# Moving narrow and side work in a fused two-block transformer kernel: gate columns, expert layer start and end, mixer output

### What is the reference?

```python
def hier_moe(x, wr_g, br_g, wr_e, br_e, w_gate, w_up, w_down):
    ...
    _, g_idx = lax.top_k(g_logits, 1)
    g_w = jnp.take_along_axis(g_prob, g_idx, axis=-1)[:, 0]
    ...
    top_v, top_i = lax.top_k(e_logits, MOE_TOP_K)
    e_w = jax.nn.softmax(top_v, axis=-1) * g_w[:, None]
    expert_id = g_idx * EXPERTS_PER_GROUP + top_i
    gates = jnp.einsum('nk,nke->ne', e_w, jax.nn.one_hot(expert_id, N_EXPERTS, dtype=f32))
    ...
        h = jax.nn.silu(xc @ wg) * (xc @ wu)
        h = (h.reshape(-1, N_EXPERTS, EXPERT_HIDDEN) * gc[..., None]).reshape(-1, N_EXPERTS * EXPERT_HIDDEN)
        return h @ wd
```

### What does the change do?

Six things are moved or rewritten.

- The first mixer's gate columns (`Narrow`): 48 products with the tokens stationary and 8 columns moving become 16 with the gate columns stationary (high and low side by side) and 256 tokens moving; ScalarE copies the result, and two small products with a stacked identity (`twin`) turn it and add the two parts, after the first convolution tile's projection.
- Expert layer, start: the counting products run in fp32r (3 for 5); the four groups' one-hots come ahead of the overflow one-hots and the overflow group's number (`dve_over`); GpSimd begins its low parts after `moe.group` in place of `moe.P`; 3 `busy` products for 6. The overflow gather, the gates (in two fp32r parts) and the turned one-hots stand between the weight tiles of the first pass.
- Expert layer, end: the last down projection runs one half of the columns after the other, and each half is placed once for both token halves; ScalarE copies it ahead of the next stage's splits.
- The norms behind the expert layers: sums by column half; `idle` rises from 7 to 10 and from 20 to 25 `busy` products.
- Second block's mixer: ScalarE takes the squares of the attention output; the output's transposes stand one weight tile earlier; scale and gate are one operation for each head.
- There too, the spatial gating unit's norm uses Ln and Exp for the root, and Gelu stands at one place.

```diff
...
-        self.idle = {(1, 0): 20 if chained else 7 if q == 1 else 4, (0, 0): 2}
+        self.idle = {(1, 0): 25 if chained else 10 if q == 1 else 4, (0, 0): 2}
...
+        if self.q in (1, 3):
+            self.dve_sum(dve, 1, 0)
+            self.dve_sum(dve, 0, 0)
+            self.dve_sum(dve, 1, 1)
+            self.dve_mean(dve, 1)
+            self.dve_sum(dve, 0, 1)
+            self.dve_mean(dve, 0)
+            self.dve_first(dve, 1, 0)
...
+        b = pe.open(*self.name, "T")
+        pe.wait_ge(S.vdone, *self.name, "w")
+        for k in range(8):
+            w = self.w2[:, k, :, :].rearrange("p a f -> p (a f)")
+            pe.await_T(k)
+            if k < 7:
+                pe.mm(b[0:2 * n, 0:256], w, S.hH[:, k, :], k == 0, False)
+                pe.mm(b[0:n, 0:256], w[:, 0:n], S.hL[:, k, :], False, False)
+            else:
+                pe.mm(b[0:n, 0:256], w[:, 0:n], S.hL[:, k, :], False, False)
+                ins = pe.mm(b[0:2 * n, 0:256], w, S.hH[:, k, :], False, True)
+        pe.out(ins, (*self.name, "T"))
...
+    def pe_fold(self, pe):
+        S, n = self.S, self.n
         b = pe.open(*self.name)
-        pe.wait_ge(S.vdone, *self.name, "w")
-        for t in range(2):
-            for k in range(8):
-                pe.await_T(k, t)
-                ins = pe.mm3(b[:, n * t:n * t + n], S.h_stat(k, t), (wh[:, k, :], wl[:, k, :]), k == 0, k == 7)
+        pe.wait_ge(S.acted, *self.name, "T")
+        for t in range(2):
+            ins = pe.mm(b[:, n * t:n * t + n], self.rows[0:2 * n, 128 * t:128 * t + 128], self.twin[0:2 * n, :],
+                        True, True)
...
+            if j == 0:
+                self.narrow.pe_fold(pe)
...
+            if u == 0:
+                for k in range(8):
+                    self.pe_first(pe, 0, k, k + 1)
+                    if 1 <= k < 5:
+                        self.pe_gather_over(pe, (k - 1) // 2 * 4, (k - 1) % 2)
+                    elif k == 5:
+                        self.pe_gates(pe)
+                    elif k > 5:
+                        self.pe_turn_hot(pe, k - 6)
+                self.pe_turn_hot(pe, 2)
...
-        tri = S.C["tri"][:, 0:128]
+        S, n, hot = self.S, self.layer, self.hot
         b = pe.open("moe.cum", n)
         pe.busy(b, 4)
         pe.wait_ge(S.vdone, "moe.og", n)
-        pe.mm(b[:, 0:4], tri, og[:, 0, :], True, True)
-        pe.mm(b[:, 4:8], S.ones, og[:, 0, :], True, False)
-        pe.mm(b[:, 4:8], tri, og[:, 1, :], False, True)
-        pe.mm(b[:, 8:12], S.ones, og[:, 0, :], True, False)
-        pe.out(pe.mm(b[:, 8:12], S.ones, og[:, 1, :], False, True), ("moe.cum", n))
+        pe.mm(b[:, 0:12], self.tri, hot[:, 0:12], True, False)
+        pe.mm(b[:, 4:12], self.all, bc(hot[:, 0:4], 1, 2), False, False)
+        pe.out(pe.mm(b[:, 8:12], self.all, hot[:, 4:8], False, True), ("moe.cum", n))
...
-                    pe.busy(b, 6)
-                    for t in range(2):
-                        pe.wait_ge(S.vdone, "moe.P", n, t)
-                        pe.wait_ge(S.acted, "moe.rH", n, t)
+                    pe.busy(b, 3)
                 for t in range(2):
+                    pe.wait_ge(S.vdone, "moe.P", n, t)
+                    pe.wait_ge(S.acted, "moe.rH", n, t)
...
+    def pe_down_last(self, pe, yb):
+
+        S, n, m0 = self.S, self.layer, pe.half
+        hT = self.hT[1]
+        pe.wait_ge(S.acted, "moe.hh", n, 19)
+        pe.wait_ge(S.vdone, "moe.hl", n, 19)
+        for i in range(2):
+            cols = slice(512 * i, 512 * i + 512)
+            for j in range(4):
+                hh, hl = hT[:, 128 * j:128 * j + 128], hT[:, 512 + 128 * j:640 + 128 * j]
+                pe.wait_ge(S.hi, "half", m0 + j)
+                h, l = S.split(m0 + j)
+                pe.mm(yb[i], hh, h[:, cols], False, False)
+                pe.mm(yb[i], hl, h[:, cols], False, False)
+                pe.low(m0 + j)
+                ins = pe.mm(yb[i], hh, l[:, cols], False, j == 3)
+                if i or j == 3:
+                    pe.out(ins, *([("half", m0 + j)] if i else []), *([("moe.last", n, i)] if j == 3 else []))
+        pe.half += 4
+        pe.tile += 4
+
+    def pe_place_last(self, pe, half):
+
+        S, n, cols = self.S, self.layer, slice(512 * half, 512 * half + 512)
+        low = slice(1024 + 512 * half, 1536 + 512 * half)
+        pe.wait_ge(S.acted, "moe.pt", n, 2)
+        pe.wait_ge(S.acted, "moe.yH", n, 4, half)
+        for t in (1, 0):
+            pe.mm(S.accs[2 * t + half], self.PT[:, 1024 + 128 * t:1152 + 128 * t], self.xr[:, 4, cols], False, False)
+        pe.wait_ge(S.vdone, "moe.yL", n, 4, half)
+        for t in (1, 0):
+            pe.out(pe.mm(S.accs[2 * t + half], self.PT[:, 1024 + 128 * t:1152 + 128 * t], self.xr[:, 4, low],
+                         False, True), ("rows", self.norm + 1, t, half))
...
+            elif u == 20:
+                for i in range(2):
+                    act.wait_ge(S.product, "moe.last", n, i)
+                    act.cp(self.xr[:, 4, 512 * i:512 * i + 512], S.bank["moe.y", n, i], ("moe.yH", n, 4, i))
+                act.tile += 4
+                act.split_next(2)
...
+        for t in range(2):
+            dve.tt(self.P[:, t, 0:512].rearrange("p (g s) -> p g s", g=4), bc(iota, 1, 4),
+                   bc(self.pos[:, t, :], 2, 128), ALU.is_equal, ("moe.P", n, t))
+
+    def dve_over(self, dve):
+
+        S, n = self.S, self.layer
+        iota = S.C["iota"]
+        c = S.bank["moe.cum", n]
         dve.rsum(self.over, self.oc)
         dve.ts(self.over, self.over, -129.0, None, ALU.add, ALU.bypass)
         for t in range(2):
-            dve.tt(self.P[:, t, 0:512].rearrange("p (g s) -> p g s", g=4), bc(iota, 1, 4),
-                   bc(self.pos[:, t, :], 2, 128), ALU.is_equal)
             dve.ts(self.P[:, t, 512:640], iota, self.over[:, t:t + 1], None, ALU.is_equal, ALU.bypass,
-                   ("moe.P", n, t))
+                   ("moe.Po", n))
         full = self.full
...
-        pool.wait_ge(self.S.vdone, "moe.P", self.layer, 1)
+        pool.wait_ge(self.S.vdone, "moe.group", self.layer)
...
-            if k == 0:
+            if k == 7:
...
         act.act(S.warm, S.eps, ACT.Sqrt)
+        for t in range(2):
+            act.wait_ge(S.product, "s.o", n, t)
+            for h in range(4):
+                act.eng.activation(self.y[:, t, 128 * h:128 * h + 128], S.bank["s.o", n, t][:, 128 * h:128 * h + 128],
+                                   ACT.Square, accum_out=self.rms[:, t, h:h + 1]).then_inc(
+                    act.done.sem, act.done.step(("s.ss", n, t)))
+            act.split_next(1)
         act.fed()
         for t in range(2):
             act.wait_ge(S.vdone, "s.rv", n, t)
             act.act(self.rms[:, t, 8:12], self.rms[:, t, 4:8], ACT.Sqrt, ("s.rv", n, t))
+        act.fed(2)
+        for t in range(2):
+            take_quarter_act(act, S, t, 0, "s.yT", n)
         act.fed(3)
-        for t in range(2):
-            take_quarter_act(act, S, t, 0, "s.yT", n)
-        act.fed(2)
 
...
+        dve.stt(x, x, st[:, 0:1], self.aux["slng"], ALU.subtract, ALU.mult)
         dve.wait_ge(S.acted, "s.nv", n, t)
-        dve.rcp(st[:, 1:2], st[:, 3:4])
-        dve.ts(x, x, st[:, 0:1], st[:, 1:2], ALU.subtract, ALU.mult)
-        dve.tt(x, x, self.aux["slng"], ALU.mult)
-        dve.tt(x, x, self.aux["slnb"], ALU.add, ("s.sv", n, t))
+        dve.stt(x, x, st[:, 3:4], self.aux["slnb"], ALU.mult, ALU.add, ("s.sv", n, t))
```

More of the change, by code:

```diff
@@ L1115, in __init__ @@
         self.cmask = R.get(256)
+        self.rows = R.get(256)
         R = Room(S.experts_r, 29696 - EXPERT_ROOM)
@@ L1118, in __init__ @@
         self.bias = [Bias(S, n, self.aux["rel"][0:64, :], rel, self.stage[n], ohm[:, n, :], tmp) for n in range(2)]
-        self.narrow = Narrow(S, self.aux["wif"], 8, "ab.if")
+        self.narrow = Narrow(S, self.aux["wif"], 8, self.aux["twin"], self.rows, "ab.if")
     def pe(self, pe):
@@ L1288, in act @@
         act.log_exp()
+        self.narrow.act(act)
         for j, i in enumerate(CONV):
@@ L1930, in __init__ @@
         self.PT = R.get(1280)
+        self.tri, self.all, self.hot = self.PT[:, 256:384], self.PT[:, 384:512], self.PT[:, 512:524]
+        self.g2 = self.PT[:, 1040:1056].rearrange("p (a f) -> p a f", a=2)
         R = Room(S.experts, 1024 * XRAW)
@@ L1980, in pe @@
             if u == 0:
-                self.pe_gates(pe)
-                self.pe_gather_over(pe)
                 yb = [pe.open("moe.y", n, i) for i in range(2)]
                 tb = [pe.open("moe.T", n, i) for i in range(2)]
-            else:
+            elif u < 20:
                 self.pe_down(pe, u - 1, yb)
[L1987 to L1990, removed]
+        self.pe_down_last(pe, yb)
+        for half in range(2):
+            self.pe_place_last(pe, half)
     def pe_route(self, pe):
@@ L2051, in pe_gates, with pe_gather_over, pe_turn_hot @@
         pe.wait_ge(S.vdone, "moe.g4", n)
+        pe.wait_ge(S.vdone, "moe.Po", n)
```

(73 more changed lines are left out.)

82 lines of the change are left out of this document (43 added, 39 removed).

### What does the profiler show before the change?

The page is one execution under the profiler, slowest core; times in us unless marked ns, Lnnn a source line. Parts: engine busy times, 40 slices in busy tenths (PEclk is TensorE's granted clock), DMA queues, the critical chain, the costliest instruction groups (busy, mean ns, idle before and its releaser), DMA issues.

```text
span 3045.7 us, 48018 instructions
## 1 busy us (share of the span) xinstructions
PE 2965.1 (97%) x17456; PEld 2593.8 (85%) x17456; DVE 2214.0 (73%) x4106; ACT 1847.1 (61%) x2949; POOL 1111.9 (37%) x945
## 2 busy tenths in 40 slices
PE   8999999998999999999999999999999999999998
PEld 7778888776788877799999988887789999988887
DVE  4469999435799976677777577776669677667777
ACT  4658888444688875555666555554555666555554
POOL 3530000341100004588777500002578877720000
PEclk9999999999999999999999999999999999999999
DMA  6359999541799973357666777775346666677776
GB/s 212 118 196 352 374 374 367 207 165 66 260 373 368 370 293 111 120 185 221 207 202 203 229 245 242 242 242 180 112 161 220 210 202 202 207 250 242 242 242 204
DMA packets 203995, 701.74 MB, mean 230 GB/s; under 512 B 23602, under 2 KB 24754, under 8 KB 203504
## 3 DMA queue, kind: packets, MB, share of 16 engines
q1 hardware_dynamic: 170640, 619.07, 59.4%
q10 hardware_dynamic: 21056, 40.07, 3.5%
q0 software_dynamic: 12064, 39.52, 3.3%
HBM read 659.77 MB, written 38.80 MB: 229 GB/s over the span
## 4 chain that ended last, share of the span: by engine, by line
PE 92%; DVE 5%; ACT 1%; DMA 1%; issue 1%; POOL 0%; DVEq 0%; SPq 0%; ACTq 0%
PE ps L604 90%; PE ps L620 1%; DVE hrow L105 1%; DVE arena L95 1%; DVE ps L105 1%; DMA rawb<-in_s_T 0%; DVE hL L95 0%; ACT splitb L518 0%; DMA hrow<-in_x_rows 0%; DVE arena L100 0%; ACT arena L159 0%; DMA rawb<-in_s_out 0%; ACT hH L159 0%; DVE arena L105 0%; DVE experts L95 0%
## 5 line engine op out<-in xcount | busy, mean ns | idle before, releaser
L518 ACT ACTIVATE splitb<-rawb 128x512 fp32r<-128x512 f32 (+1 forms) x1306 | 827.2, 638 | 765.7 <-PE ps L604 677.7
L545 POOL TENSOR_TENSOR splitb<-rawb,splitb 128x512 fp32r<-128x512 f32 x739 | 954.5, 1304 | 769.8 <-ACT splitb L518 760.8
L604 PE MATMUL ps<-hH,splitb 128*128 128x256 f32 x5248 | 990.7, 285 | 9.6 <-ACT splitb L518 2.3
L604 PEld LDWEIGHTS ps<-hH,splitb 128*128 128x128 f32 x5248 | 839.5, 193 | 16.8 <-issue 9.9
L604 PE MATMUL ps<-splitb,hid 128*128 128x512 f32 x3444 | 788.3, 389 | 0.0
L604 PEld LDWEIGHTS ps<-splitb,hid 128*128 128x128 f32 x3444 | 646.3, 188 | 135.0
L604 PE MATMUL ps<-hL,splitb 128*128 128x256 f32 x2624 | 745.9, 284 | 0.0
L545 DVE TENSOR_TENSOR splitb<-rawb,splitb 128x512 fp32r<-128x512 f32 (+1 forms) x567 | 393.6, 713 | 180.4 <-ACT splitb L518 179.6
L604 PEld LDWEIGHTS ps<-hL,splitb 128*128 128x128 f32 x2624 | 507.1, 193 | 0.5
L604 PE MATMUL ps<-experts_r 128*128 128x512 f32 (+2 forms) x1364 | 338.0, 397 | 11.4 <-ACT experts_r L159 8.6
L604 PEld LDWEIGHTS ps<-experts_r 128*128 128x128 f32 (+1 forms) x1364 | 256.3, 195 | 67.9 <-ACT experts_r L159 7.5
(11 more groups left out here) (173 smaller groups left out, 3261.1 us busy)
## 6 DMA issues: line engine op xcount, KB each, us to landing
rawb<-in_peer_u SPq DMA_DIRECT2D x256, 512.0 KB, 3.9
rawb<-in_peer_v SPq DMA_DIRECT2D x256, 512.0 KB, 4.2
experts<-in_moe_gu SPq DMA_DIRECT2D x228, 512.0 KB, 5.4
experts<-in_moe_d SPq DMA_DIRECT2D x108, 512.0 KB, 5.4
rawb<-in_moe_gu SPq DMA_DIRECT2D x92, 512.0 KB, 5.4
aux<-spill POOLq DMA_DIRECT2D x128, 256.0 KB, 4.4
spill<-gb ACTq DMA_DIRECT2D x120, 256.0 KB, 4.1
rawb<-in_moe_d SPq DMA_DIRECT2D x52, 512.0 KB, 5.3
```

The source lines that it names most:

```text
L518: self.eng.activation(S.split(m)[0], S.raw(n)[:, off:off + w], ACT.Copy).then_inc(S.hi.sem, S.hi.step(("half", m)))
L545: self.eng.tensor_tensor(l, raw, h.bitcast(F32), ALU.subtract).then_inc(self.low.sem, self.low.step(("half", m), *([("raw", n)] if last el ...
L604: return self.eng.matmul(o, w, x, start=start, stop=stop)
```

### How fast was the old version?

| | before |
|---|---|
| time, median of 3 | 3040.8 us |
| the profiled execution's own time | 3047.53 us |
| its span | 3045.7 us |
| granted TensorE clock, mean | 0.987 |
| PE (TensorE matmul) busy | 2965.1 us, 97% |
| PEld (weight load) busy | 2593.8 us, 85% |
| DVE (VectorE) busy | 2214.0 us, 73% |
| ACT (ScalarE) busy | 1847.1 us, 61% |
| POOL (GpSimd) busy | 1111.9 us, 37% |
| HBM traffic | 229 GB/s over the span |
| PE's share of the chain that ended last | 92% |

### Did it help?

Change in run time: -1.1%.

The changed kernel takes 3007.3 us, the median of 4 runs (3001.8 to 3012.1), beside 3041.6 us of the kernel before in the same comparison: 34.3 us less, a ratio of 0.9888 with a 95% interval of 0.9868 to 0.9908. The profiled execution took 3005.0 us. It is compared with a profiled execution before of 3047.5 us, which was itself 6 us above its median, so the pair of traces shows 42.5 us between the spans, 8 us more than the medians.

A forecast was written before the change was run, and what follows sets the result against it. TensorE, busy for 97% of the span, was taken to bound the kernel. Terms of 4.6 and 3 (first mixer), 10, 5 and 4 us sum to 26.6; three quarters, 20 us, were kept: 3021 us, range 3009 to 3033.

The forecast's parts named there:

- The mixers of the second block: Second block's mixers: the output's transposes come earlier, though ScalarE's copies still stand behind splits; 2 us each, 4 in all.
- A quarter off the sum: Whole kernel: later waits will take some gain back, so three quarters of 26.6 us are kept, 20 us.
- The first mixer: First mixer's gates: eighteen products for 48 narrow ones save 4.6 us, and a clock no longer lowered by them 3 us.
- The start of each expert layer: Spread narrow work keeps the clock, 2.1 us with cheaper gates about 1; VectorE operation off the gather's way, 2; about 5 each.
- The end of each expert layer: ScalarE's five splits before the awaited copy go, half the copying is hidden, norm sums end later; net 2.5 us each.
- The way to a slower kernel: Expert layers' first pass: ScalarE and VectorE split late, TensorE stalls some 10 us each, time near 3048 us; slower 0.04.

### Why was the prediction wrong: two mixers sized at 4 us gave 13.6, and a quarter was taken off for nothing?

The kernel became 34.3 us faster because TensorE, which is busy for 97% of the span and bounds it, has less work in a few places, waits less, and has its clock fall to one half less often. The largest share comes from the two mixers of the second block, 13.6 us; the first mixer's gate products give 8.1, the start of the expert layers 8.3, their end 4.7. These sizes, read from stretches of the traces, add up to 34.7 us. The forecast was 20 us, three quarters of a sum of 26.6. Two of its steps failed, the mixers' term and the quarter taken off: with either one alone put right it would have come to 3014 us, with both to about 3005.

- **The mixers of the second block, forecast 2 us each.** This is the term that failed. The forecast looked at the output alone (earlier transposes) and left the spatial norm out of the sum, which put it at nothing without a reason. With the output part alone undone, the stretch of the output got 3.0 to 3.1 us longer in each mixer. With the norm part alone undone (Sqrt, reciprocal and three full-width VectorE operations in place of Ln, Exp and two, and Gelu at two places) each mixer got 3.9 us longer, and the whole kernel took 3017.1 us instead of 3007.3. Of the 3.9 us, 2.3 are TensorE's waits for a longer chain on VectorE and 1.6 the lower clock behind them. The mixers take 108.1 and 109.0 us on average in three traces of their old code, and 101.7 and 101.8 us in the new: 13.6 us. The norm was on the path although TensorE was busy for nearly all of this stretch: the few us of waits for VectorE over the pair products in the trace before, 1.4 in one mixer and 3.4 in the other, pointed at it.
- **A quarter off the sum, because "later waits will take some of it back".** This step failed too. Nothing was taken back behind the changes: the later expert passes take 321.7 us in both traces, the retrieved experts between 831.3 and 836.1 us whichever code stands ahead of them, and the gains of the single stretches add up to the whole. The one new wait of size, 3.3 us for ScalarE's copies behind the first expert pass, lies inside the start of the expert layers, whose measured gain is already net of it. The undiscounted sum of 26.6 us would have given 3014 us. What it still lacks are the mixers, which gave 9.6 us more than forecast, while the other terms gave 1.5 us less together.
- **The first mixer, forecast 7.6 us (4.6 for fewer products, 3 for the clock).** The narrow products were rightly named as what lets the clock fall, but the total, 8.1 us, came out near by luck, since the parts came the other way round and their errors cancel. With the old 48 products and their 8 columns read 32 times over, the stretch up to the first scores was 4.9 us shorter and the kernel took 3038.6 us beside 3044.6 us. So about 4.9 us are the clock and 3.2 us the fewer products.
- **The start of each expert layer, forecast 5 us, about 4 measured.** From the gather's start to the third pass the old code takes 34.7 us. The new takes 31.8 us in three readings, at a clock of 1.00, and 33.3 us in three others, at 0.95: 2.2 us less on average. The forecast gave that to the side work spread between weight tiles, and this is wrong. With the side work put back behind the pass the stretch took 31.7 us at a clock of 1.00 in both layers, and the kernel 3001.0 us beside 3044.6 us of the kernel before: spreading is worth nothing, and TensorE waits 3.3 us for ScalarE's copies in it. That the size came near is luck. The gates' fp32r form alone gave 0.9 and 2.7 us of it in the kernel before, at a clock that still fell. What else kept the clock up stays open. Ahead of the gather, 2.9 us went in the first layer and about 1 us in the second, where the traces vary by more than that, against 2 us forecast for each: the VectorE operation on four columns took 2.29 us when GpSimd had begun 0.15 us before it, and 0.16 us now that GpSimd begins behind it. This was read from the traces and not tested by a run of its own.
- **The end of each expert layer, forecast 2.5 us each, measured 3.1 and 1.6.** Right as far as the traces show, and not tested by a run of its own: TensorE's wait of 3.3 us for ScalarE's copies is gone in both layers, while its waits for the norm behind them rise from 1.1 to 1.4 us and from 1.3 to 2.8 us, 0.9 us on average where 1 us was counted. In four traces of old code and four of new the two stretches fall from 28.6 to 25.5 us and from 52.8 to between 50.5 and 51.3 us.
- **The way to a slower kernel** (late splits stalling TensorE for 10 us in each layer) did not come: no wait for splits showed in the stretch, only the 3.3 us for copies, which the gain outweighs.

The share of the clock can be bounded from the profiles' granted clock: 0.988 is the median of the kernel before and 0.9945 of the changed one, so the time lost to the half clock is at most 36.5 us (0.012 of 3042) before and at most 16.5 us (0.0055 of 3007) after, a fall of some 20 of the 34.3 us. This is an estimate, and rather too high, since for some of that time TensorE was waiting anyway. The Trainium skill (TensorE: Matmul & The Clock Gate, "What's actually happening") names two states of this clock, full and one half. The traces agree, with windows at 1.00 and at 0.50. Before it fell in the first mixer, the engine had begun the 48 narrow products, in a window of 7.70 us that the profile counts as fully busy and whose granted clock is 0.69 on average.

### What carries over to other kernels?

On a kernel that one engine bounds, look at each change of an off-path engine for the few waits that it ends, and put every part of the diff into the sum, also those for which no large row stands. A discount for gains that might be lost later needs a row that shows the later wait. Read the granted clock beside busy time: a stretch that is fully busy at half clock is a cost that busy shares hide, and taking away what goes before it (narrow products, waits) gives back more than its own time.

### What did the runs show of the hardware?

- Forty-eight products with 8 moving columns took 7.3 us at a mean granted clock of 0.69, and the same with 256 moving columns 5.5 us at 1.00: more columns cost less time.
- Executions of one and the same kernel differ by the clock: of 13 runs of the kernel before on one chip the slowest, 3049.1 us, has a mean granted clock of 0.986, and the fastest, 3036.1 us, 0.990. A stretch of old code (the first mixer up to its scores) varied from 61.6 to 65.7 us in three traces, so one pair of traces can overstate a gain, here by 8 us.
- A VectorE operation on four columns with two inputs in SBUF, of 0.16 us, took 2.29 us beside a GpSimd operation of about 2.4 us (two took 4.76) that had begun 0.15 us before it, and so ended about when that one did. The Trainium skill (SBUF — State Buffer, "SBUF: two separate sides") describes an exclusive lock on a port pair that both engines share, held for the whole instruction; these rows agree.
